# Feed-forward up projections of the second block: the high and low activations in one product of 512 columns

## The chip, the core and the metric

The kernel runs on one core of one Trainium2 chip. The metric is the device time of one execution in microseconds (us), the median over several executions. TensorE (PE) multiplies matrices into PSUM banks; VectorE (DVE) and ScalarE (ACT) work elementwise between PSUM and SBUF; POOL (GpSimd) hardly works in the stage told of here; SP issues the transfers from HBM. PE's weight loads are shown as an engine of their own, PEld. Each engine carries out its instructions in program order and waits where an instruction asks for a semaphore's value.

## The reference, cut to what matters

Two transformer-like blocks run one after the other on 256 tokens of 1024 features. The second block has two layers, and each ends with a gated feed-forward network:

```
def swiglu_ffn(x, w_in, w_out):
    gu = x @ w_in
    g, u = gu[..., :D_FF_2], gu[..., D_FF_2:]
    return (jax.nn.silu(g) * u) @ w_out

def second_block(...):
    ...
    for l in range(DEPTH):
        ...
        h = h + rms_norm_2(mixed, norm_mix_post[l])
        f = swiglu_ffn(rms_norm_2(h, norm_ffn_pre[l]), w_ffn_in[l], w_ffn_out[l])
        h = h + rms_norm_2(f, norm_ffn_post[l])
```

DEPTH is 2 and D_FF_2 is 2816, so that w_in has 5632 columns. All is in 32-bit floats.

## The kernel before, in words

Features lie on the 128 partitions and tokens along the free axis. PE multiplies in a shortened 32-bit format (fp32r), so every operand is split into a high part that the format holds and a low part, the rest: x = x_hi + x_lo and w = w_hi + w_lo. A product is then three matmuls for each of its 8 slices of 128 features (k): w_hi with x_hi, w_hi with x_lo, w_lo with x_hi, all added up in one PSUM bank (`split_product`, lines 386 to 388).

The weights come as tiles of 128x1024 (512 KB). Each tile passes through four steps: SP loads it into `ring` (4 slots), ACT copies it to `weights_hi` (`split_hi`, line 329, 4 slots), DVE subtracts to get `weights_lo` (`split_lo`, line 336, 4 slots), and PE multiplies with it. AHEAD is 4: when PE has finished tile t, ACT may split tile t+4 into the slot that came free, then DVE, and PE needs it three tiles later. SP loads tile t+8 once DVE has made the low part of tile t+4.

Class `Ffn` (line 2961) is one feed-forward network. Its up stage, `self.up`, has 44 tiles, in turn a block of g (even tiles) and the block of u that belongs to it (odd tiles); a block is 128 features of 256 tokens and fills half of a PSUM bank, and four banks are used in turn (0 to 3). The first three tiles are multiplied together, slice by slice, as the slices of x become ready; the others one after the other. When an even tile t is done, DVE multiplies the bank with `rstd` (line 3005), and ACT takes silu of that (line 2993). When the odd tile t+1 is done, DVE multiplies that silu with the bank (line 3012), rounds the result to `hidden_hi` (line 3014) and subtracts to get `hidden_lo` (line 3016). The order on each engine is written out by hand in `walk`: per tile DVE does its `empty` first and then `split_lo` of tile t+4, and ACT does `split_hi` of tile t+4 first and then its `empty` (`late=True`).

The down stage follows with 8 blocks of three tiles, over 8, 8 and 6 slices of the hidden features. Its third tile reads the last six of the 22 blocks of hidden features, and PE waits for them at that point (`ready`, semaphore `ffn_values`).

The rest (norms, attention, the recurrence, the first block) is not touched by the change.

## Time and profile before

| what | value |
|---|---|
| median of 3 executions | 1867.08 us (1863.0 to 1868.79) |
| the profiled execution's own time | 1865.92 us |
| its span in the trace | 1864.0 us |
| busy share: PE, PEld, DVE, ACT, POOL | 96%, 84%, 65%, 47%, 8% |
| mean granted clock of TensorE | 0.985 of full speed |
| first up stage, second up stage, about | 1330 to 1462 us, 1658 to 1792 us of the span |

The busy shares are means over the whole program, whose stages have different limits. What the change is worth is read from the two up stages and from the start of the down stage behind each.

### The profile page before, as it was taken

Reading aid. Unit: us, or ns where it says so; the run is one execution under the profiler, and the core shown is the slowest. Engines: PE = TensorE matmul, PEld = TensorE weight load, DVE = VectorE, ACT = ScalarE, POOL = GpSimd, SP = SyncE. Lnnn points to the kernel's source line nnn. Section 1 sums busy time; section 2 is a strip of 40 time slices with the busy share of each in tenths; the row PEclk is TensorE's granted clock in tenths of the full one; section 3 lists DMA queues with packets and bytes.
Section 4 is the critical chain, followed back from the end, with each engine's and each line's share of the span. In section 5 each row is a group of like instructions: output and inputs, shape, how many; then the busy total and the mean of one; then the engine's idle time right before and its main releaser. Section 6 shows DMA issues by size and latency. Waiting matters only on the chain.

```text
span 1864.0 us, 38942 instructions
## 1 busy us (share of the span) xinstructions
PE 1782.8 (96%) x15448; PEld 1570.3 (84%) x15448; DVE 1204.5 (65%) x1947; ACT 878.2 (47%) x1463; POOL 144.2 (8%) x133
## 2 busy tenths in 40 slices
PE   6999999999999999999999999999999999899997
PEld 3784677788888878777888999999899998689997
DVE  3787864786678675434556775577676556757653
ACT  3426633542143235455444664457644463464443
POOL 0002002000000100023431000100100000010000
PEclk9999989999999999999999999999999999899999
DMA  8664013365555523210005555534365644036563
GB/s 328 226 231 144 1 47 120 112 195 173 169 168 164 163 93 128 83 51 5 4 14 163 159 180 188 185 126 147 123 200 182 177 151 139 1 102 204 183 175 104
DMA packets 71038, 256.68 MB, mean 138 GB/s; under 512 B 7552, under 2 KB 11520, under 8 KB 69760
## 3 DMA queue, kind: packets, MB, share of 16 engines
q1 hardware_dynamic: 70912, 254.87, 41.9%
q8 instruction: 95, 1.56, 0.4%
q14 instruction: 31, 0.25, 0.0%
HBM read 253.79 MB, written 1.05 MB: 137 GB/s over the span
## 4 chain that ended last, share of the span: by engine, by line
PE 86%; DVE 6%; ACT 4%; issue 2%; DMA 1%; SPq 0%; POOL 0%; DVEq 0%; ACTq 0%; POOLq 0%
PE bank L386 24%; PE bank L388 23%; PE bank L387 23%; PE bank L378 2%; PE bank L2085 1%; DMA arena<-ada_w 1%; ACT weights_hi L329 1%; PE bank L1071 1%; PE bank L2110 1%; DVE weights_lo L336 1%; PE bank L2090 1%; PE bank L1056 1%; PE bank L405 1%; DVE a L2383 1%; ACT arena L2275 1%
## 5 line engine op out<-in xcount | busy, mean ns | idle before, releaser
L386 PE MATMUL bank<-x_hi,weights_hi 128*128 128x256 f32 (+1 forms) x2008 | 638.5, 318 | 24.9 <-DVE x_lo L424 6.3
L388 PE MATMUL bank<-x_hi,weights_lo 128*128 128x256 f32 (+1 forms) x2008 | 628.6, 313 | 0.0
L387 PE MATMUL bank<-x_lo,weights_hi 128*128 128x256 f32 (+1 forms) x2008 | 628.5, 313 | 0.0
L336 DVE TENSOR_TENSOR weights_lo<-ring,weights_hi 128x1024 fp32r<-128x1024 f32 x374 | 458.5, 1228 | 225.6 <-ACT weights_hi L329 222.6
L329 ACT ACTIVATE weights_hi<-ring 128x1024 fp32r<-128x1024 f32 x374 | 393.0, 1055 | 406.1 <-PE bank L388 404.5
L386 PEld LDWEIGHTS bank<-x_hi,weights_hi 128*128 128x128 f32 x2008 | 385.5, 192 | 59.9 <-issue 24.3
L387 PEld LDWEIGHTS bank<-x_lo,weights_hi 128*128 128x128 f32 x2008 | 386.0, 192 | 22.7 <-issue 1.7
L388 PEld LDWEIGHTS bank<-x_hi,weights_lo 128*128 128x128 f32 x2008 | 385.5, 192 | 21.7
L388 PE MATMUL bank<-hidden_hi,weights_lo 128*128 128x256 f32 (+1 forms) x864 | 271.7, 314 | 0.0
L386 PE MATMUL bank<-hidden_hi,weights_hi 128*128 128x256 f32 (+1 forms) x864 | 271.7, 314 | 0.0
L387 PE MATMUL bank<-hidden_lo,weights_hi 128*128 128x256 f32 (+1 forms) x864 | 271.7, 314 | 0.0
L386 PEld LDWEIGHTS bank<-hidden_hi,weights_hi 128*128 128x128 f32 x864 | 164.8, 191 | 10.0
L387 PEld LDWEIGHTS bank<-hidden_lo,weights_hi 128*128 128x128 f32 x864 | 164.8, 191 | 10.0
L388 PEld LDWEIGHTS bank<-hidden_hi,weights_lo 128*128 128x128 f32 x864 | 164.8, 191 | 9.9
L493 POOL TENSOR_TENSOR a<-a 128x512 f32<-128x512 f32 (+1 forms) x24 | 35.2, 1467 | 716.3 <-ACT a L486 542.2
L1593 ACT ACTIVATE tmp<-bank 128x512 f32<-128x512 f32 (+1 forms) x64 | 31.4, 490 | 121.9 <-PE bank L388 118.5
L493 POOL TENSOR_TENSOR mix<-mix 128x256 f32<-128x256 f32 x24 | 24.0, 998 | 513.9 <-ACT mix L486 513.3
L2275 ACT ACTIVATE arena<-bank 128x512 f32<-128x512 f32 x80 | 42.3, 600 | 44.0 <-PE bank L2090 43.9
L1492 DVE SCALAR_TENSOR_TENSOR h<-bank,mod,h 128x256 f32 (+1 forms) x64 | 28.7, 480 | 52.3 <-PE bank L388 52.3
L1613 DVE TENSOR_TENSOR a<-tmp 128x512 f32<-128x512 f32 (+1 forms) x64 | 35.7, 557 | 30.0 <-ACT tmp L1593 30.0
L683 DVE SCALAR_TENSOR_TENSOR tmp<-a 128x1024 f32<-128x1024 f32 x32 | 39.6, 1237 | 18.5 <-DMA a<-ada_t 17.9
L405 PE MATMUL bank<-tables 128*128 128x256 f32 x204 | 48.7, 391 | 2.3 <-ACT mix L1875 2.3
(384 smaller groups left out, 2183.3 us busy)
## 6 DMA issues: line engine op xcount, KB each, us to landing
ring<-mlp_w SPq DMA_DIRECT2D x128, 512.0 KB, 4.2
ring<-w_ffn_in SPq DMA_DIRECT2D x88, 512.0 KB, 3.3
a<-ada_t SPq DMA_DIRECT2D x32, 512.0 KB, 3.4
mix<-ada_t SPq DMA_DIRECT2D x32, 512.0 KB, 4.1
ring<-w_ffn_out SPq DMA_DIRECT2D x32, 512.0 KB, 3.5
ring<-gdn_w_in SPq DMA_DIRECT2D x24, 512.0 KB, 3.3
ring<-even_w_in SPq DMA_DIRECT2D x18, 512.0 KB, 5.0
arena<-ada_w SPq DMA_DIRECT2D x4, 2048.0 KB, 22.6
```

What stands on the lines that cost most here:

```text
L329: nc.scalar.activation(w_hi[:, g % AHEAD, :], ring[:, g % RAW, :], ACT.Copy).then_inc(hi_done[g % AHEAD].sem, 1)
L336: nc.vector.tensor_tensor(w_lo[:, g % AHEAD, :], ring[:, g % RAW, :], w_hi[:, g % AHEAD, :].bitcast(F32), ALU.subtract).then_inc(lo_done[g ...
L378: last = pe.matmul(dst, lhs(k), rhs(k), start=start and k == 0, stop=stop and k == nk - 1)
L386: pe.matmul(dst, lhs[0](k), rhs[0](k), start=start and k == 0, stop=False)
L387: pe.matmul(dst, lhs[0](k), rhs[1](k), start=False, stop=False)
L388: last = pe.matmul(dst, lhs[1](k), rhs[0](k), start=False, stop=stop and k == nk - 1)
L405: pe.matmul(bank[b][:, 0:2 * P].rearrange("p (o c) -> p o c", o=2), ident, still, start=True, stop=True)
L493: nc.gpsimd.tensor_tensor(self.sq(0), self.sq(0), self.sq(k), ALU.add).then_inc(squares_added.sem, 1)
L683: ins = nc.vector.scalar_tensor_tensor(out=(unread, w)[z], in0=w, scalar=1.0, in1=conditions(x)[:, z, :], op0=ALU.mult, op1=ALU.mult, accu ...
L1593: nc.scalar.activation(tmp[:, u, 0:self.w], up.lin.bank(b)[:, 0:self.w], ACT.Relu).then_inc(relus.sem, 1)
L1613: nc.vector.tensor_tensor(a[:, u, 0:self.w], tmp[:, u, 0:self.w], tmp[:, u, 0:self.w], ALU.mult)\
L2275: ins = nc.scalar.activation(QX[:, z, c].rearrange("p m n -> p (m n)"), bank_of(p, z, c)[:, :], ACT.Copy)
```

## The change

`x_hi` and `x_lo` become the two halves of one tensor, `x_parts`, in the same place of SBUF. In the up stages of `Ffn` the matmul of `w_hi` takes both halves at once, 512 columns, and writes the whole bank: the half with index 0 gets w_hi x_hi, the half with index 1 gets w_hi x_lo. The matmul of `w_lo` with x_hi adds 256 columns to the half with index 0. A slice thus has two matmuls, of 512 and of 256 columns, and not three of 256. The two halves then have to be added: when a tile is done, ACT copies the half with index 1 to SBUF (`a[:, 4 + b]`, new line 3012 after `split_hi` of the tile's step), and DVE adds the half with index 0 to it in place (new line 3028). What read the bank before (lines 3005 and 3012 before, 3031 and 3037 now) reads that sum. The semaphores count the added steps: `ffn` three per pair of tiles (copy, silu, copy), `ffn_values` four (add, add, hidden_hi, hidden_lo).

```diff
--- before.py
+++ after.py
@@ -205,8 +205,8 @@
             pass
         hid_hi = sb("hidden_hi", [P, HIDDEN], F32R)
         hid_lo = sb("hidden_lo", [P, HIDDEN], F32R)
-        x_hi = sb("x_hi", [P, KB, T], F32R)
-        x_lo = sb("x_lo", [P, KB, T], F32R)
+        x_parts = sb("x_parts", [P, 2, KB, T], F32R)
+        x_hi, x_lo = x_parts[:, 0], x_parts[:, 1]
 
         STRIP = 32
         ada_at = 2 * HIDDEN - KB * STRIP - 512
@@ -380,6 +380,15 @@
 
         def split_product(pe, dst, lhs, rhs, nk, start=True, stop=True, before=None):
 
+            if len(rhs) == 3:
+                for k in range(nk):
+                    ends = stop and k == nk - 1
+                    if not ends:
+                        last = pe.matmul(dst, lhs[0](k), rhs[2](k), start=start and k == 0, stop=False)
+                    last = pe.matmul(dst[:, 0], lhs[1](k), rhs[0](k), start=False, stop=False)
+                    if ends:
+                        last = pe.matmul(dst, lhs[0](k), rhs[2](k), start=False, stop=True)
+                return last
             for k in range(nk):
                 if before is not None:
                     before(k)
@@ -429,6 +438,12 @@
 
         def split_x(width, start=0):
             return tuple((lambda k, x=x: x[:, k, start:start + width]) for x in (x_hi, x_lo))
+
+        def split_x_beside():
+            return split_x(LAT) + ((lambda k: x_parts[:, :, k, 0:LAT]),)
+
+        def beside(n):
+            return bank[n][:, :].rearrange("p (s t) -> p s t", s=2)
 
 
         class Norm:
@@ -1387,6 +1402,11 @@
                 self.lin = Linear(evac, nblocks, banks, first)
                 assert n % body == 0 and body % AHEAD == 0 and self.blocks % banks == 0
 
+            def out(self, n):
+
+                return self.lin.bank(n)[:, 0:self.width] if len(self.x) == 2 else \
+                    self.lin.bank(n)[:, :].rearrange("p (s t) -> p s t", s=2)
+
             def done(self, n):
 
                 return n * (UNITS * self.per) + UNITS * (self.tiles.first + self.per)
@@ -1397,7 +1417,7 @@
                 self.tiles.wait(pe, t, None if body is None else (body, self.body))
                 if part == 0:
                     self.lin.free(pe, n, None if body is None else body * self.blocks)
-                split_product(pe, self.lin.bank(n)[:, 0:self.width], self.tiles.parts(t),
+                split_product(pe, self.out(n), self.tiles.parts(t),
                               tuple((lambda k, x=x: x(k0 + k)) for x in self.x), nk, start=part == 0, stop=part + 1 == self.per)\
                     .then_inc(block_done.sem, UNITS)
 
@@ -1408,7 +1428,7 @@
                     for t in range(FIRST):
                         self.tiles.wait(pe, t)
                         self.lin.free(pe, t)
-                last = split_products(pe, [self.lin.bank(n)[:, 0:self.width] for n in range(FIRST)],
+                last = split_products(pe, [self.out(n) for n in range(FIRST)],
                                       [self.tiles.parts(n) for n in range(FIRST)], self.x, x.nk, lambda k: x.ready(pe, k),
                                       x.order[begun:end], x.order[0], x.order[-1])
                 if end == x.nk:
@@ -2965,20 +2985,20 @@
                 self.pre = Deferred(vector("norm_ffn_pre_2")[:, l * KB:(l + 1) * KB], slice(0, LAT))
                 w = d["w_ffn_in_2"][l]
 
-                self.up = Projection(None, whole(), 2 * F2B, LAT, split_x(LAT), evac_dve, banks=4)
+                self.up = Projection(None, whole(), 2 * F2B, LAT, split_x_beside(), evac_dve, banks=4)
                 self.up.tiles.place = lambda i, t: dyn(w, i * 2 + (t // 2 + F2B * (t % 2)))
                 self.down = Projection(lambda n, r: dyn(d["w_ffn_out_2"][l], n, r[0], r[1]), whole(F2B), KB, LAT,
                                        tuple((lambda k, x=x: x[:, k, :]) for x in hid_b), evac_act, body=3 * AHEAD, first=6)
                 self.down.lin.before = None
                 self.post = Post(self.down, vector("norm_ffn_post_2")[:, l * KB:(l + 1) * KB], tmp[:, 0, LAT:T])
-                self.silus, self.values = B["ffn"].take(F2B), B["ffn_values"].take(2 * F2B)
+                self.silus, self.values = B["ffn"].take(3 * F2B), B["ffn_values"].take(4 * F2B)
 
             def pe(self, pe):
                 self.up.pe(pe, self.pre, lambda: self.pre.norm.pe_sums(pe))
 
                 def ready(part):
                     k0, nk = self.down.rows[part]
-                    pe.wait_ge(B["ffn_values"].sem, self.values + 2 * (k0 + nk))
+                    pe.wait_ge(B["ffn_values"].sem, self.values + 4 * (k0 + nk))
                 self.down.pe(pe, ready=ready)
                 self.post.pe_sums(pe)
 
@@ -2987,8 +3007,10 @@
                 self.pre.norm.act_root(act)
 
                 def empty(i, n, b):
+                    u = b // 2
+                    act.wait_ge(block_done.sem, self.up.done(n))
+                    nc.scalar.activation(a[:, 4 + b, 0:LAT], beside(b)[:, 1], ACT.Copy).then_inc(B["ffn"].sem, 1)
                     if b % 2 == 0:
-                        u = b // 2
                         act.wait_ge(evac_dve.sem, n + (self.up.lin.base + 1))
                         nc.scalar.activation(tmp[:, u, 0:LAT], a[:, 2 + u, 0:LAT], ACT.Silu).then_inc(B["ffn"].sem, 1)
                 self.up.walk(act, split_hi, empty, late=True, apart=1)
@@ -3000,19 +3022,22 @@
 
                 def empty(i, n, b):
                     u = b // 2
-                    dve.wait_ge(block_done.sem, self.up.done(n))
+                    dve.wait_ge(B["ffn"].sem, (i * 2 + u) * 3 + (self.silus + 1 + b % 2 * 2))
+                    low = a[:, 4 + b, 0:LAT]
+                    val, added = B["ffn_values"].sem, (i * 2 + u) * 4 + (self.values + 1 + b % 2)
+                    nc.vector.tensor_tensor(low, low, beside(b)[:, 0], ALU.add).then_inc(val, 1)
+                    dve.wait_ge(val, added)
                     if b % 2 == 0:
-                        nc.vector.tensor_tensor(a[:, 2 + u, 0:LAT], bank[b][:, 0:LAT], rstd[:, 0:LAT], ALU.mult)\
+                        nc.vector.tensor_tensor(a[:, 2 + u, 0:LAT], low, rstd[:, 0:LAT], ALU.mult)\
                             .then_inc(evac_dve.sem, 1)
                         return
                     j = i * 2 + u
-                    at, val = bass.ds(j, 1), B["ffn_values"].sem
+                    at = bass.ds(j, 1)
                     hi, lo = (x[:, at, :].rearrange("p o t -> p (o t)") for x in hid_b)
-                    dve.wait_ge(B["ffn"].sem, j + (self.silus + 1))
-                    nc.vector.tensor_tensor(a[:, u, 0:LAT], tmp[:, u, 0:LAT], bank[b][:, 0:LAT], ALU.mult).then_inc(evac_dve.sem, 1)
+                    nc.vector.tensor_tensor(a[:, u, 0:LAT], tmp[:, u, 0:LAT], low, ALU.mult).then_inc(evac_dve.sem, 1)
                     dve.wait_ge(evac_dve.sem, n + (self.up.lin.base + 1))
                     nc.vector.tensor_copy(hi, a[:, u, 0:LAT]).then_inc(val, 1)
-                    dve.wait_ge(val, j * 2 + (self.values + 1))
+                    dve.wait_ge(val, j * 4 + (self.values + 3))
                     nc.vector.tensor_tensor(lo, a[:, u, 0:LAT], hi.bitcast(F32), ALU.subtract).then_inc(val, 1)
                 self.up.walk(dve, split_lo, empty)
                 self.post.dve(dve, x)
```

In the rows of instructions below a row shows the line, the operation, output<-inputs, the output's shape and, in brackets, the semaphores it waits for; `block_done` tells that PE has finished a tile, `evac_dve` that DVE has made the product which ACT's silu or the rounding reads, `b2_ffn` counts ACT's steps and `b2_ffn_values` DVE's.

ACT in the loop of the up stage, one pair of tiles, before:

```order
L329 ACTIVATE weights_hi<-ring 128x1024 [waits block_done]
L2992 ISA
L2993 ACTIVATE tmp<-a 128x256 [waits evac_dve]
L328 REGISTER_ALU [waits weights_here3]
L329 ACTIVATE weights_hi<-ring 128x1024 [waits block_done]
```

And the same pair now:

```order
L329 ACTIVATE weights_hi<-ring 128x1024 [waits block_done]
L3011 ISA
L3012 ACTIVATE a<-bank 128x256 [waits block_done]
L3014 REGISTER_ALU
L3015 ACTIVATE tmp<-a 128x256 [waits evac_dve]
L328 REGISTER_ALU [waits weights_here3]
L329 ACTIVATE weights_hi<-ring 128x1024 [waits block_done]
L3011 ISA
L3012 ACTIVATE a<-bank 128x256 [waits block_done]
```

Each tile has a copy of its bank (line 3012) behind the high part of the tile four further on; in an even tile silu (now line 3015) stands behind that copy, and the next high part behind silu, as before.

DVE at the start of the up stage's loop, one pair of tiles, before:

```order
L3005 TENSOR_TENSOR a<-bank,rstd 128x256 [waits block_done]
L335 REGISTER_ALU
L336 TENSOR_TENSOR weights_lo<-ring,weights_hi 128x1024 [waits weights_hi2]
L3003 ISA
L3011 ISA [waits block_done]
L3012 TENSOR_TENSOR a<-tmp,bank 128x256 [waits b2_ffn]
L3013 REGISTER_ALU
L3014 ISA [waits evac_dve]
L3014 COPY hidden_hi<-a 128x256
L3015 ISA
L3016 REGISTER_ALU [waits b2_ffn_values]
L3016 TENSOR_TENSOR hidden_lo<-a,hidden_hi 128x256
```

And now, up to the second product of the pair:

```order
L3028 TENSOR_TENSOR a<-a,bank 128x256 [waits b2_ffn]
L3029 ISA
L3031 TENSOR_TENSOR a<-a,rstd 128x256 [waits b2_ffn_values]
L335 REGISTER_ALU
L336 TENSOR_TENSOR weights_lo<-ring,weights_hi 128x1024 [waits weights_hi2]
L3025 REGISTER_ALU
L3028 TENSOR_TENSOR a<-a,bank 128x256 [waits b2_ffn]
L3029 REGISTER_ALU
L3037 TENSOR_TENSOR a<-tmp,a 128x256 [waits b2_ffn_values]
L3038 ISA
L3039 ISA [waits evac_dve]
L3039 COPY hidden_hi<-a 128x256
```

An addition (line 3028) stands ahead of each product; it waits for ACT's copy where the product waited for PE, and the product waits for the addition. The low part of tile t+4 (line 336) still stands last in each tile's step.

## Rows read from the trace of the kernel before

**Rows 1.** The page's chain that ended last, shares by engine

```profile
PE 86%; DVE 6%; ACT 4%; issue 2%; DMA 1%; SPq 0%; POOL 0%; DVEq 0%; ACTq 0%; POOLq 0%
```

**Rows 2.** The two up stages: length, busy time by engine, clock, DMA

```profile
1344.00:1464.80 120.80, 120.79 (x1005) 120.69 (x1006) 84.98 (x131) 53.19 (x66) 0.00 (x0) 1.00 0.58 188
...
1668.00:1790.00 122.00, 121.56 (x1012) 120.67 (x1011) 84.08 (x130) 55.20 (x70) 0.00 (x0) 1.00 0.55 179
```

**Rows 3.** TensorE's timeline, matmuls of 256 and of 512 columns: start, duration, engine, line

```profile
599.63 0.39 PE L387 MATMUL bank<-hidden_lo,weights_hi 128*128 128x512 f32 x1
...
607.79 0.39 PE L387 MATMUL bank<-hidden_lo,weights_hi 128*128 128x512 f32 x1
...
1379.79 0.28 PE L388 MATMUL bank<-x_hi,weights_lo 128*128 128x256 f32 x1
...
1384.83 0.28 PE L388 MATMUL bank<-x_hi,weights_lo 128*128 128x256 f32 x1
```

**Rows 4.** First weight loads of tiles 4 and 5 in the first up stage

```profile
1344.00 0.19 PEld L386 LDWEIGHTS bank<-x_hi,weights_hi 128*128 128x128 f32 x1 [0.64 <-issue]
...
1347.05 0.19 PEld L386 LDWEIGHTS bank<-x_hi,weights_hi 128*128 128x128 f32 x1
```

**Rows 5.** ScalarE's timeline in the first up stage

```profile
1341.57 1.04 ACT L329 ACTIVATE weights_hi<-ring 128x1024 fp32r<-128x1024 f32 x1
...
1342.63 1.28 ACT L2993 ACT_TABLE_LOAD   x1
...
1343.92 0.42 ACT L2993 ACTIVATE tmp<-a 128x256 f32<-128x256 f32 x1
...
1351.20 0.42 ACT L2993 ACTIVATE tmp<-a 128x256 f32<-128x256 f32 x1 [1.60 <-DVE a L3005]
...
1351.53 1.04 ACT L329 ACTIVATE weights_hi<-ring 128x1024 fp32r<-128x1024 f32 x1
...
1358.87 1.06 ACT L329 ACTIVATE weights_hi<-ring 128x1024 fp32r<-128x1024 f32 x1 [1.82 <-PE bank L388]
...
1359.83 0.40 ACT L2993 ACTIVATE tmp<-a 128x256 f32<-128x256 f32 x1
```

**Rows 6.** VectorE's timeline in the first up stage

```profile
1342.65 1.23 DVE L336 TENSOR_TENSOR weights_lo<-ring,weights_hi 128x1024 fp32r<-128x1024 f32 x1 [0.19 <-ACT weights_hi L329]
...
1348.31 0.41 DVE L3012 TENSOR_TENSOR a<-tmp,bank 128x256 f32<-128x256 f32 x1
...
1348.86 0.29 DVE L3014 CAST hidden_hi<-a 128x256 f32 x1
...
1349.28 0.43 DVE L3016 TENSOR_TENSOR hidden_lo<-a,hidden_hi 128x256 f32 x1
...
1349.62 1.22 DVE L336 TENSOR_TENSOR weights_lo<-ring,weights_hi 128x1024 fp32r<-128x1024 f32 x1
...
1350.75 0.42 DVE L3005 TENSOR_TENSOR a<-bank,rstd 128x256 f32<-128x256 f32 x1
...
1359.96 1.23 DVE L336 TENSOR_TENSOR weights_lo<-ring,weights_hi 128x1024 fp32r<-128x1024 f32 x1 [0.66 <-ACT weights_hi L329]
```

**Rows 7.** ScalarE by line and shape, readers of half a bank

```profile
L2691 ACT ACTIVATE a<-bank,vectors 128x256 f32<-128x256 f32 x32 | 15.2, 475 | 0.0
...
L486 ACT ACTIVATE mix<-bank 128x256 f32<-128x256 f32 x32 | 12.4, 387 | 32.5 <-PE bank L388 32.5
```

**Rows 8.** Waits in the second up stage: total us, times, longest us

```profile
DVE hidden_hi L3014 <- DVE a L3012: 1.8, 11, 0.2
```

**Rows 9.** Second up stage: a low part, the high part reusing its ring slot

```profile
1676.92 1.21 DVE L336 TENSOR_TENSOR weights_lo<-ring,weights_hi 128x1024 fp32r<-128x1024 f32 x1
...
1683.86 1.06 ACT L329 ACTIVATE weights_hi<-ring 128x1024 fp32r<-128x1024 f32 x1 [1.51 <-DMA ring<-w_ffn_in]
```

**Rows 10.** Border to the first down stage: the last hidden_lo, the third down tile

```profile
1460.74 0.42 DVE L3016 TENSOR_TENSOR hidden_lo<-a,hidden_hi 128x256 f32 x1
...
1465.23 0.28 PE L386 MATMUL bank<-hidden_hi,weights_hi 128*128 128x256 f32 x1
```

## The prediction, made before the changed kernel was run

> **What bounds the kernel now.** I read the chain of work that ended last first: PE holds 86% of it [rows 1]. That is a mean, so I then took the busy time of the two up stages alone: in the first, PE is busy for 120.79 of 120.80 us at the full granted clock, which is 2.4 GHz, DVE for 84.98 and ACT for 53.19 [rows 2]. The up stages are bound by PE. The timeline of PE gives the price of a matmul as the distance of two starts, not as its length, since matmuls overlap: 42 of 256 columns from 1379.79 to 1384.83, 0.120 us each; 36 of 512 columns (of a stage of the first block) from 599.63 to 607.79, 0.2267 us each [rows 3]. Columns at 2.4 GHz would be 0.1067 and 0.2133, so each matmul pays 0.0133 besides, whatever its width. A tile of 24 matmuls is 2.88 us, a pair (an even and an odd tile) 5.76.
>
> DVE and ACT have slack in this mean, but the reader should look at the one place where they have none. Tile 4 needs the high and low part made after tile 0; PE's first weight load of tile 4 has 0.64 us of idle time before it, and starts at 1344.00 [rows 4], 0.12 after that low part (1342.65 and 1.23 long, [rows 6]). So each up stage begins with ACT and DVE late, and before the change they catch up.
>
> **What the change takes from PE.** Per slice one 0.0133 goes: 0.2267+0.120=0.3467 instead of 0.360, 0.107 per tile, 5.55 us per pair. For 88 tiles that is 9.4 us. I see no row with the two widths in turn; bounds are no saving at all (5.76) and no fixed cost at all (16 times 0.320, 5.12 us per pair). I take 5.55, since both widths pay the same 0.0133.
> The Trainium skill (TensorE: Matmul & The Clock Gate, "Back-to-back issue gap") puts the distance of isolated matmuls at the columns over 2.4 GHz plus 2.5 ns, which speaks against the change: it would save 0.02 us per tile, an estimate of 1.8 us for 88 tiles. The trace differs from it, with 13.3 ns here.
>
> **What it adds.** Per tile, ACT copies half a bank and DVE adds 128x256. ACT's other readers of half a bank take 0.387 us on average, or 0.475 where they scale by a vector [rows 7]; the copy has no vector, so I take 0.38, its bounds are these two. The addition reads a bank and SBUF as line 3012 does, 0.41 to 0.42, and the product behind it reads SBUF alone as line 3016 does, 0.42 to 0.43: no difference to speak of [rows 6]. The added busy time per pair is about 0.8 us on each of the two engines. DVE alone would bear it: per pair 2 additions with the wait of the next instruction for them (0.56 each), product 0.34, product with wait 0.56, rounding with wait 0.42, hidden_lo 0.34, two low parts at 1.14 make 5.06 us, under 5.55.
>
> But the steps now wait for each other in turn. In an even tile DVE's addition waits for ACT's copy, ACT's silu for DVE's product, and behind silu in ACT's queue stand the high part of the next step and the copy of the odd tile; behind DVE's addition of the odd tile stand the product, hidden_hi, hidden_lo and the low part that PE needs. Once ACT and DVE are late, one pair of tiles takes one round of this loop, whatever PE does. The round, by starts:
> - even addition to product: an instruction of 0.41 and the one that waits for it, 1348.31 to 1348.86 [rows 6], 0.55 to 0.56; I take 0.56.
> - product 0.42 long, and silu 0.03 after its end (1350.75 [rows 6], 1351.20 [rows 5]): 0.45.
> - silu to the next high part: 1351.20 to 1351.53 [rows 5], 0.33.
> - high part to copy: as from 1358.87 to 1359.83 [rows 5], 0.96.
> - copy 0.38, and DVE 0.03 after ACT's end (1358.87 plus 1.06, then 1359.96 [rows 5, 6]): 0.41.
> - odd addition to product 0.56, product to rounding 0.56.
> - rounding to hidden_lo: 1348.86 to 1349.28, 0.42; hidden_lo to the low part: to 1349.62, 0.34; low part to the next even addition: to 1350.75, 1.13 to 1.14 [rows 6].
> The sum is 5.73 us per pair. That is 0.18 above PE's new pair: PE then waits for the low part of every odd tile, and nearly its whole gain per tile goes into that wait. Other waits are shorter: an even tile's low part ends 2.12 after its addition (0.56+0.34+1.22) and frees a ring slot, and the high part that reuses the slot starts about 2.6 and one round after that addition (behind the odd tile's copy), so a transfer has 6.2 us; the longest case I see before, with ACT kept waiting by the transfer, took 5.7 (1676.92 plus 1.21, to 1683.86 [rows 9]).
>
> **The start.** The first three tiles are bound by PE; their 8 slices cost 3 times 0.0133 less each, so the high part for tile 4 starts 0.32 earlier, at 1341.25 instead of 1341.57 [rows 5]. Then, with the steps above: copy 1342.21, addition 1342.62, product 1343.18, low part at 1343.52 (it stood behind one DVE step before, now behind the copy and two), done 1344.74, PE 0.12 later at 1344.86: 0.86 late against 1344.00 [rows 4]. ACT loads silu's table (1.28 [rows 5]) behind the copy, about 1342.61 to 1343.89, so silu starts at 1343.90, as before; then high part 1344.23, copy 1345.19, addition 1345.60, product 1346.16, rounding 1346.72, hidden_lo 1347.14, low part 1347.48, next even addition 1348.62. From there it is 5.73 us per pair, and never less than PE could use, so nothing is caught up.
>
> **The end.** Tile 42's addition is 20 pairs on: 1348.62 + 114.60 = 1463.22. Tile 43's addition comes 2.71 later (0.56+0.45+0.33+0.96+0.41), the last hidden_lo 1.54 after that and takes 0.42: done 1467.89. Before it was done at 1461.16 and nobody waited, as the third tile of the down stage began at 1465.23 [rows 10]. Now that tile waits: weights at 1468.01, and with the 0.10 by which a tile's first matmuls run slower after a wait (tile 5 loads at 1347.05 [rows 4], and 41 tiles of 2.88 from there end at 1465.13, not 1465.23) 1468.1. That is 2.9 us later, and behind it the down stage is PE's own again and makes up nothing. The second network has the same steps and much the same busy times [rows 2], so 5.8 us in all.
>
> The profiled execution took 1865.92 us, its span 1864.0; the sum makes 1871.7 of that. Its time lies 1.2 below the median of the three runs shown, 1867.08, and on that I forecast **1872.9 us**, 0.31% slower.
>
> **The rivals.** I call faster or slower what differs by over 0.3%, 5.6 us here, about what a measurement of this kernel can tell from no change.
> 1. The round is shorter, 5.55 to 5.68, say by quicker waits than I read. At 5.62 both networks gain 20 times 0.11 twice, 4.4, on the forecast: 1868.5; at 5.55 the end is 0.7 earlier than before, 1865.7. For it: DVE's own 5.06. Against: each link has a row. No change to be told. 0.22.
> 2. The loop does not bind at all (not slower; decided where a round falls below 5.55, or where ACT finds the high part's slot ahead of silu). PE is then 0.86 late at the start and gains 0.107 in each of 40 tiles, 3.4 us per network: 1860.3. For it: ACT is busy for under half of the stage [rows 2]. Against: both engines are late from tile 4 on, so that ACT's idle time lies in front of silu where it can't be used, as 1.60 us did before while DVE was late [rows 5]. 0.08.
> 3. The round is longer: the copy at 0.475 (0.09 more), and each of three waits of DVE for itself 0.02 more, as in the second network, where 11 of the waits of rounding for the product are 1.8/11=0.16 idle and not 0.14 [rows 8]. That is 5.88, 20 times 0.15 more at the end of each: 1878.9. 0.17.
> 4. The wide matmul saves nothing: PE's pair stays at 5.76, the start is 1.18 late, and the last hidden_lo comes 0.32 later than forecast, 1873.5: within the forecast's case.
>
> By the Trainium skill's 2.5 ns the start would be 0.06 earlier, not 0.32, an estimate of 0.5 us over both networks; the loop hides the rest.
>
> **How the numbers follow.** The forecast (a round of 5.68 to 5.80, 1870.9 to 1875.7) has 0.53, rival 1 0.22, rival 2 0.08, rival 3 0.17. The range takes in the forecast and rivals 1 and 3: 1865.0 to 1879.0, and leaves 0.08 and some tail out. The bound of 0.3%, 1872.7, lies in the middle of the forecast's case: I give 0.31 of its 0.53 to slower, with rival 3 0.48; the other 0.22 with rival 1 0.44 to no change; faster is 0.08.
>
> **What the profile after would show.** PE's starts in the up stages 0.2267 and 0.120 apart; PE waiting for line 336 some 0.1 to 0.2 us ahead of each odd tile, about 3.5 us per network; even additions 5.73 us apart from the third tile on; ACT idle ahead of silu in each pair, ended by DVE's product, and no longer idle for PE; weight load of tile 4 near 1344.9; a wait of 1.5 us or so for the last hidden_lo ahead of the third down tile. Wrong it is if the even additions follow PE (5.55 apart, ACT's high part ended by PE): then rival 2. If they are 5.8 or more apart, a link is mis-sized, and the row shows which.

## The result, and the profile after

In the first six runs of each the changed kernel took 1861.29 us in the median (1860.52 to 1864.34), the kernel before 1868.97: a ratio of 0.9965, 95% interval 0.995 to 0.998, faster where I had forecast slower. Timed again later, with 12 runs beside 29 of the kernel before, it took 1862.27 against 1863.9: 0.9993 (0.9981 to 1.0005), no change that can be told. The two up stages together gain 1.32 and 1.38 us in its two traces (table below); why the first runs show more is the first experiment.

The chain that ended last, by engine:

```profile
PE 85%; DVE 7%; ACT 5%; issue 2%; DMA 1%; SPq 0%; POOL 0%; DVEq 0%; ACTq 0%; POOLq 0%
```

The two up stages from their fifth tile on: length, busy time of PE, PEld, DVE, ACT, POOL, granted clock, DMA share, GB/s:

```profile
1344.37:1464.80 120.43, 119.54 (x694) 104.65 (x695) 100.28 (x174) 62.86 (x109) 0.00 (x0) 1.00 0.58 186
1668.00:1790.00 122.00, 119.52 (x695) 104.57 (x695) 101.81 (x176) 64.48 (x111) 0.00 (x0) 1.00 0.57 183
```

As in [rows 1, 2], PE bounds the stage, now with a third fewer matmuls. Its timeline shows the waits and the price of a tile (start, duration; L390 is the last matmul of a tile, of tiles 4, 5 and 43 here):

```profile
1344.37 0.50 PE L387 MATMUL bank<-x_parts,weights_hi 128*128 128x512 f32 x1 [1.59 <-DVE weights_lo L336]
...
1347.03 0.40 PE L390 MATMUL bank<-x_parts,weights_hi 128*128 128x512 f32 x1
1348.31 0.49 PE L387 MATMUL bank<-x_parts,weights_hi 128*128 128x512 f32 x1 [0.89 <-DVE weights_lo L336]
...
1348.64 0.28 PE L388 MATMUL bank<-x_parts,weights_lo 128*128 128x256 f32 x1
...
1350.38 0.28 PE L388 MATMUL bank<-x_parts,weights_lo 128*128 128x256 f32 x1
...
1350.96 0.40 PE L390 MATMUL bank<-x_parts,weights_hi 128*128 128x512 f32 x1
...
1458.11 0.40 PE L390 MATMUL bank<-x_parts,weights_hi 128*128 128x512 f32 x1
1458.34 0.28 PE L395 MATMUL bank<-hidden_hi,weights_hi 128*128 128x256 f32 x1
```

Only tiles 4 and 5 wait. From 1350.96 to 1458.11 stand 38 tiles of 2.82, so a slice is 0.3525 us and a pair 5.64; within tile 5, behind its wait, a slice is 0.348 (1348.64 to 1350.38, five).

This trace reaches the stage 0.50 earlier than the trace of before (a low part ahead of it: 1281.53, before 1282.03). Its weight load of tile 4, 1344.36, is therefore 1344.86 on that clock, and tile 5's, 1348.30, is 1348.80: late by 0.86 and by 1.75 against [rows 4]. How tile 4 comes to its time, on ACT and then on DVE:

```profile
1340.87 1.05 ACT L329 ACTIVATE weights_hi<-ring 128x1024 fp32r<-128x1024 f32 x1
```

```profile
1342.21 0.42 DVE L3028 TENSOR_TENSOR a<-a,bank 128x256 f32<-128x256 f32 x1 [0.79 <-ACT a L3012]
1342.67 0.42 DVE L3031 TENSOR_TENSOR a<-a,rstd 128x256 f32<-128x256 f32 x1
1343.01 1.22 DVE L336 TENSOR_TENSOR weights_lo<-ring,weights_hi 128x1024 fp32r<-128x1024 f32 x1
```

One pair on DVE, and the same pair on ACT:

```profile
1370.08 0.41 DVE L3028 TENSOR_TENSOR a<-a,bank 128x256 f32<-128x256 f32 x1
1370.53 0.43 DVE L3031 TENSOR_TENSOR a<-a,rstd 128x256 f32<-128x256 f32 x1
1370.87 1.22 DVE L336 TENSOR_TENSOR weights_lo<-ring,weights_hi 128x1024 fp32r<-128x1024 f32 x1
1372.66 0.42 DVE L3028 TENSOR_TENSOR a<-a,bank 128x256 f32<-128x256 f32 x1 [0.57 <-ACT a L3012]
1373.12 0.42 DVE L3037 TENSOR_TENSOR a<-tmp,a 128x256 f32<-128x256 f32 x1
1373.68 0.29 DVE L3039 CAST hidden_hi<-a 128x256 f32 x1
1374.10 0.42 DVE L3041 TENSOR_TENSOR hidden_lo<-a,hidden_hi 128x256 f32 x1
1374.44 1.22 DVE L336 TENSOR_TENSOR weights_lo<-ring,weights_hi 128x1024 fp32r<-128x1024 f32 x1
1375.58 0.41 DVE L3028 TENSOR_TENSOR a<-a,bank 128x256 f32<-128x256 f32 x1
```

```profile
1370.99 0.42 ACT L3015 ACTIVATE tmp<-a 128x256 f32<-128x256 f32 x1 [2.65 <-DVE a L3031]
1371.31 1.04 ACT L329 ACTIVATE weights_hi<-ring 128x1024 fp32r<-128x1024 f32 x1
1372.26 0.36 ACT L3012 ACTIVATE a<-bank 128x256 f32<-128x256 f32 x1
```

The loop is there: silu waits 2.65 for DVE's product, the odd addition waits for the copy. But a round is 5.50 us (1370.08 to 1375.58), shorter than PE's 5.64, and stays so to the end of the stage (16 rounds of silu from 1370.99 to 1458.90, 5.49 each). So the loop, late at the start, gains 0.14 us per pair on PE and catches up: near the end ACT's high part of odd tiles waits for PE. The last hidden_lo is done at 1462.44, before the third down tile needs it: 1458.34, where the down stage begins, plus two tiles of 2.88 is 1464.10.

```profile
1455.72 1.06 ACT L329 ACTIVATE weights_hi<-ring 128x1024 fp32r<-128x1024 f32 x1 [0.68 <-PE bank L390]
...
1458.90 0.42 ACT L3015 ACTIVATE tmp<-a 128x256 f32<-128x256 f32 x1 [1.85 <-DVE a L3031]
```

```profile
1462.01 0.43 DVE L3041 TENSOR_TENSOR hidden_lo<-a,hidden_hi 128x256 f32 x1
```

### The profile page after: what moved, and what is told of

Its sections match the earlier page's. It is cut to its first block, busy times and chain, and to the rows that moved or that the text cites. A ratio compares the mean times of both kernels' runs of the same rounds, so it can differ in the third digit from the quotient of the medians.

```text
span 1858.8 us, 37840 instructions
## 1 busy us (share of the span) xinstructions
PE 1772.5 (95%) x14744; PEld 1528.0 (82%) x14744; DVE 1235.8 (66%) x2035; ACT 898.8 (48%) x1551; POOL 145.6 (8%) x133
## 4 chain that ended last, share of the span: by engine, by line
PE 85%; DVE 7%; ACT 5%; issue 2%; DMA 1%; SPq 0%; POOL 0%; DVEq 0%; ACTq 0%; POOLq 0%
PE bank L395 19%; PE bank L397 19%; PE bank L396 19%; PE bank L387 7%; PE bank L388 4%; PE bank L378 2%; DMA arena<-ada_w 1%; PE bank L2105 1%; PE bank L390 1%; ACT weights_hi L329 1%; PE bank L1086 1%; PE bank L2130 1%; DVE weights_lo L336 1%; PE bank L2110 1%; ACT arena L2295 1%
## 5 line engine op out<-in xcount | busy, mean ns | idle before, releaser
L395 PE MATMUL bank<-x_parts,weights_hi 128*128 128x256 f32 (+1 forms) x1304 | 436.6, 335 | 20.3 <-DVE x_parts L433 6.3
L396 PE MATMUL bank<-x_parts,weights_hi 128*128 128x256 f32 (+1 forms) x1304 | 428.7, 329 | 0.0
L397 PE MATMUL bank<-x_parts,weights_lo 128*128 128x256 f32 (+1 forms) x1304 | 428.5, 329 | 0.0
L395 PEld LDWEIGHTS bank<-x_parts,weights_hi 128*128 128x128 f32 x1304 | 249.3, 191 | 52.2 <-issue 17.7
L396 PEld LDWEIGHTS bank<-x_parts,weights_hi 128*128 128x128 f32 x1304 | 249.5, 191 | 22.8 <-issue 1.7
L397 PEld LDWEIGHTS bank<-x_parts,weights_lo 128*128 128x128 f32 x1304 | 249.4, 191 | 21.7
L387 PE MATMUL bank<-x_parts,weights_hi 128*128 128x512 f32 x616 | 221.8, 399 | 8.7 <-DVE weights_lo L336 5.0
L388 PE MATMUL bank<-x_parts,weights_lo 128*128 128x256 f32 x704 | 184.3, 281 | 0.0
L387 PEld LDWEIGHTS bank<-x_parts,weights_hi 128*128 128x128 f32 x616 | 115.9, 188 | 35.7 <-issue 10.8
L388 PEld LDWEIGHTS bank<-x_parts,weights_lo 128*128 128x128 f32 x704 | 133.1, 189 | 8.2 <-issue 0.8
L3015 ACT ACTIVATE tmp<-a 128x256 f32<-128x256 f32 x44 | 18.4, 419 | 105.7 <-DVE a L3031 105.6
```

Of the source, the lines that this page charges most:

```text
L387: last = pe.matmul(dst, lhs[0](k), rhs[2](k), start=start and k == 0, stop=False)
L388: last = pe.matmul(dst[:, 0], lhs[1](k), rhs[0](k), start=False, stop=False)
L395: pe.matmul(dst, lhs[0](k), rhs[0](k), start=start and k == 0, stop=False)
L396: pe.matmul(dst, lhs[0](k), rhs[1](k), start=False, stop=False)
L397: last = pe.matmul(dst, lhs[1](k), rhs[0](k), start=False, stop=stop and k == nk - 1)
```

## The experiments

To tell a stage's gain from what varies elsewhere, I measure each up stage between two low parts of line 336 that every kernel has: the 209th and the 277th of the 374 for the first stage with its first down tiles, the 309th and the 357th for the second. For the changed kernel, timed again, the first pair is:

```profile
1282.35 1.22 DVE L336 TENSOR_TENSOR weights_lo<-ring,weights_hi 128x1024 fp32r<-128x1024 f32 x1
...
1490.02 1.23 DVE L336 TENSOR_TENSOR weights_lo<-ring,weights_hi 128x1024 fp32r<-128x1024 f32 x1 [1.65 <-ACT weights_hi L329]
```

| kernel | first stage, us | second, us | both against before | median, us | ratio to before, 95% |
|---|---|---|---|---|---|
| before, its first trace | 208.32 | 147.66* | | 1868.97 | |
| before, run again | 208.33 | 146.19 | 0 | 1862.79 | 0.9997 (0.9984 to 1.0011) |
| changed | 207.68 | 145.52 | -1.32 | 1861.29 | 0.9965 (0.995 to 0.998) |
| changed, run again | 207.66 | 145.48 | -1.38 | 1862.27 | 0.9993 (0.9981 to 1.0005) |
| contiguous | 207.71 | 145.52 | -1.29 | 1861.02 | 0.9986 (0.9974 to 0.9998) |
| wide_only | 205.75 | 145.08* | -5.16 | 1861.91 | 0.9984 (0.9972 to 0.9997) |
| halves | 210.01 | 147.87 | +3.36 | 1866.90 | 1.0017 (1.0004 to 1.0031) |
| long_round | 212.36* | 150.15* | +5.0 | 1869.03 | 1.0018 (1.0004 to 1.0032) |
| low_first | 229.37* | 167.09* | about +39 | 1905.41 | 1.0225 (1.021 to 1.024) |
| silu_later | 207.32 | 145.11 | -2.09 | 1862.59 | 0.9989 (0.9975 to 1.0003) |
| silu_later_low_first | 206.24 | 145.63* | -4.12 | 1862.33 | 0.9987 (0.9976 to 0.9998) |
| bank_by_addition | 205.78 | 143.69 | -5.05 | 1859.09 | 0.9985 (0.997 to 1.0) |

With a star, PE ran 3.4 us at the stage's start at 1.2 GHz; a second stage with it is compared with 147.66. No trace of before has a star in the first stage, so for long_round and low_first twice the second stage's difference is counted (2.49 and 19.43; low_first ran 3.4 us more at 1.2 GHz at the end of that stretch, hence "about"). Runs of one row were timed beside before on the same chip; medians of different rows are from different chips. The rows of the first trace and of "changed" stand for 6 executions, low_first for 5, the others for 12. One execution of silu_later took 9774.67 us; why is not known, and its ratio leaves it out.

**before_again: the kernel before, unchanged.** 

> The kernel before, unchanged, for its granted clocks. The profiled executions differ by 5.2 us of span, of which the two up stages explain about 1.25. Theory A: the rest is a granted clock that differs between the two kernels in every execution, in the stretches at half clock that the trace of before shows at about 1530 (3.4 us), 1588 (13.7 us) and 1659 (3.4 us), of which the changed kernel has only the middle one with 6.8 us. Then the new executions have mean clocks at or under 0.986 (changed kernel: 0.988 to 0.990), spans of 1862 to 1869, and the new trace shows those stretches again. Theory B: the difference was chance of two executions. Then mean clocks up to 0.989 or 0.990 occur here too, and with them spans of 1860 or less.

Theory B holds. Its clocks were 0.985 to 0.991 and its times 1857.85 to 1869.07; with 35 runs beside it, those at 0.985 took 1864.1 to 1869.1, those at 0.991 1857.9 to 1860.8. Where the two traces of before differ is the second block's attention and the stage start behind it (columns as above):

```profile
1530.00:1650.00 120.00, 112.06 (x743) 95.31 (x743) 81.79 (x152) 59.85 (x143) 8.90 (x15) 0.93 0.23 76
1650.00:1664.00 14.00, 12.06 (x73) 10.97 (x72) 9.83 (x18) 9.82 (x24) 0.74 (x1) 0.88 0.34 108
```

```profile
1530.00:1650.00 120.00, 109.64 (x766) 94.19 (x767) 84.17 (x157) 63.19 (x150) 9.70 (x16) 0.99 0.24 80
1650.00:1664.00 14.00, 12.06 (x88) 10.43 (x87) 10.56 (x18) 8.46 (x21) 0.00 (x0) 1.00 0.22 71
```

From the 277th to the 309th low part the kernel before took 161.05 us in its first trace (clock 0.95 in that stretch) and 157.06 run again (0.99); the changed kernel 158.75. So of the 5.2 us between the first two spans, 1.32 is the change, as the up stages show it; of the larger rest 2.3 lie in this stretch and 1.5 at the starred start of the second up stage, where the granted clock differs, as it does between executions of one kernel. **changed_again** asked the same of the changed kernel:

> The changed kernel once more, unchanged, timed more often and beside many runs of the kernel before on the same chip. Theory A: its up stages give 0.65 us each and nothing else of it differs, the other part of its first result being stretches at half clock that come and go between executions of either kernel: 1.3 us below the kernel before, a ratio of about 0.9993 with an interval that may reach 1. Theory B: something of the change outside the up stages gives 5 us, as in the first six runs: ratio 0.9965 again, some 6.5 us.

0.9993, as theory A had it (to the last digit by luck, as the interval is 0.0024 wide); the interval leaves theory B out.

**wide_only** and **halves** do one part of the change each.

```diff
-                    act.wait_ge(block_done.sem, self.up.done(n))
-                    nc.scalar.activation(a[:, 4 + b, 0:LAT], beside(b)[:, 1], ACT.Copy).then_inc(B["ffn"].sem, 1)
...
-                    nc.vector.tensor_tensor(low, low, beside(b)[:, 0], ALU.add).then_inc(val, 1)
-                    dve.wait_ge(val, added)
...
+                        nc.vector.tensor_tensor(a[:, 2 + u, 0:LAT], bank[b][:, 0:LAT], rstd[:, 0:LAT], ALU.mult)\
```

> Only the wide matmuls are kept: VectorE reads the bank half of the high activations as in the kernel before, with no copy and no addition. It leaves out the product of high weights and low activations of the two up projections. TensorE's tile should be 2.82 us (before 2.88) with no loop between ScalarE and VectorE, and no late start: 44 tiles x 0.06 x 2 stages = 5.3 us less than before, about 1863.5 us. That is 4.0 us better than the 1.25 us that the two stages of the changed kernel gave, if the copies and additions cost what I read from their start (1.76 us at the sixth tile, in each stage). Rival: the gain of the changed kernel outside the stages (about 4 us, at half clock before) comes with the wide matmuls, and then this run is at 1859 to 1860; second rival: the start is not the price of the copies, and then it is at the changed kernel's 1861.3.

```diff
-                    ends = stop and k == nk - 1
...
+                    if start and k == 0:
+                        pe.matmul(dst, lhs[0](k), rhs[2](k), start=True, stop=False)
+                    else:
+                        pe.matmul(dst[:, 0], lhs[0](k), rhs[0](k), start=False, stop=False)
+                        pe.matmul(dst[:, 1], lhs[0](k), rhs[1](k), start=False, stop=False)
+                    last = pe.matmul(dst[:, 0], lhs[1](k), rhs[0](k), start=False, stop=stop and k == nk - 1)
```

> Only the evacuation is kept: three matmuls of 256 columns as before (the wide one stays in the first slice of each tile alone, since it opens both bank halves), with the copies of ScalarE and the additions of VectorE as in the changed kernel. TensorE's pair should be about 5.75 us, above the 5.50 us of the round of ScalarE and VectorE, so that the round costs nothing but its late start: about 1.9 us at the sixth tile of each stage, less 38 tiles x 0.007 in each, so about 1.6 per stage and 3.2 in all: 1872 us. Rival: the evacuation costs nothing at the stage's end, since the stage's tail is shorter or the start is caught up, 1868 to 1869; second rival: the higher granted clock outside the stages comes with the evacuation, and then it is under 1868 even so.

In the stages both came as expected: wide_only 2.58 less in each, halves 1.68 more in each, with tile 4 of halves waiting as in the changed kernel (1.51 for 1.59):

```profile
1347.14 0.49 PE L386 MATMUL bank<-x_parts,weights_hi 128*128 128x512 f32 x1 [1.51 <-DVE weights_lo L336]
```

So the change is a saving of 5.2 and a price of 3.4 to 3.8, and most of the price is paid at the start of each stage, where tile 5 is 1.75 late. The whole times were forecast from the first median of before, 1868.97, and came out lower than written, as before itself took 1862.88 beside these runs: halves is 4.02 over that, at clocks like those of before, so that its 1866.90 does not speak for its second rival. The median of wide_only is only 0.97 under it: its executions had clocks of 0.982 to 0.989. Its three at 0.989 took 1858.28 to 1860.20, where 15 of before at 0.989 have a median of 1862.67. Whether wide matmuls bring the lower clock or chance did is open; its trace has the stretch from the 277th to the 309th low part at 161.12, like the first trace of before, which is without the change.

**contiguous: the low activations behind the high ones.**

```diff
-            return split_x(LAT) + ((lambda k: x_parts[:, :, k, 0:LAT]),)
+            return ((lambda k: x_hi[:, k, 0:LAT]), (lambda k: x_hi[:, k, LAT:T]),
+                    (lambda k: x_hi[:, k, 0:T].rearrange("p (s t) -> p s t", s=2)))
...
+                                    low=lambda k: x_hi[:, k, LAT:T])
```

> The changed kernel with the low activations stored right behind the high ones, so that the moving operand of the wide matmul is one run of 512 columns where the changed kernel's has two runs of 256 far apart. Nothing else is moved. If the two runs cost the 0.006 us by which a slice is longer than I had put it (0.3525 instead of 0.3467), a pair falls from 5.64 to 5.55 us, still above the round of 5.50, and each stage gives about 1.8 us: 1857.7 us. Rival: a slice takes 0.3525 us whatever the layout, and the time is that of the changed kernel, 1861.3.

The rival came: 21 tiles take 59.22 us, 2.82 each, as in the changed kernel.

```profile
1399.66 0.40 PE L390 MATMUL bank<-x_parts,weights_hi 128*128 128x512 f32 x1
...
1458.88 0.40 PE L390 MATMUL bank<-x_parts,weights_hi 128*128 128x512 f32 x1
```

**long_round: the link that I had mis-sized, put back.**

```diff
                     dve.wait_ge(val, added)
+                    dve.wait_ge(block_done.sem, self.up.done(n))
```

> The changed kernel with a second wait, satisfied long before, ahead of each of VectorE's two products, so that the wait on the addition becomes an instruction of its own instead of being carried by the product. If that is what made the link from addition to product 0.45 us and not 0.56, both links of a pair grow by 0.11 us and the round from 5.50 to 5.72 us. That is above the 5.64 us of TensorE's pair, so the loop that I had forecast binds: additions 5.72 us apart, TensorE waits for the low part of the weights in every pair, the third down tile of each stage waits for the last hidden_lo, and each stage ends 2.5 to 3 us later than in the kernel before, some 5 to 6 us in all (changed kernel: 1.3 us earlier), with the last rows of the stage showing TensorE waiting. Rival: the link doesn't depend on how the wait is written, or TensorE's pair stays the bound: within 1 us of the changed kernel.

It came as forecast, not as the rival had it: DVE's addition to product is 0.55 and 0.56, the round 5.70, PE's pair 5.71 (19 pairs from 1353.37 to 1461.85), and the last hidden_lo keeps PE waiting.

```profile
1396.20 0.41 DVE L3028 TENSOR_TENSOR a<-a,bank 128x256 f32<-128x256 f32 x1
1396.75 0.42 DVE L3032 TENSOR_TENSOR a<-a,rstd 128x256 f32<-128x256 f32 x1
...
1398.88 0.42 DVE L3028 TENSOR_TENSOR a<-a,bank 128x256 f32<-128x256 f32 x1 [0.57 <-ACT a L3012]
1399.44 0.42 DVE L3038 TENSOR_TENSOR a<-tmp,a 128x256 f32<-128x256 f32 x1
...
1401.90 0.41 DVE L3028 TENSOR_TENSOR a<-a,bank 128x256 f32<-128x256 f32 x1
```

```profile
1353.37 0.40 PE L390 MATMUL bank<-x_parts,weights_hi 128*128 128x512 f32 x1
...
1461.85 0.40 PE L390 MATMUL bank<-x_parts,weights_hi 128*128 128x512 f32 x1
```

A wait of PE in that run (what for, us in total, times, longest), which the changed kernel does not have:

```profile
PE bank L395 <- DVE hidden_lo L3042: 1.4, 1, 1.4
```

silu_later, told of below, shows the same side by side: its even product waits for the addition alone and starts 0.45 behind it, its odd product waits for silu besides and starts 0.54 behind it (1373.20 to 1373.74).

Two satisfied waits per pair cost 6.3 us in the stages against the changed kernel; against before the kernel is 5.1 slower by the medians, 3.4 by the ratio.

**low_first: DVE's low part ahead of the tile's addition.**

```diff
-                self.up.walk(dve, split_lo, empty)
+                self.up.walk(dve, split_lo, empty, late=True)
```

> The changed kernel with VectorE's order turned round in the up stages: the low part of the weights four tiles ahead comes before the addition and product of a tile, not behind them. Worked out from the rows of the changed kernel: the low part of the fifth tile's weights starts at the end of its high part, 1341.95 instead of 1343.01, so that tile starts at about 1343.2 instead of 1344.37; the sixth's high part still follows the first silu, which follows the first product, now 0.9 us later: low part from about 1345.35, tile at about 1346.6 instead of 1348.31. That is 1.7 us per stage, so 3.4 us under the changed kernel and 4.7 under the kernel before, if the start is what ate the gain of the wide matmuls. Rival: the round grows with it, since the addition now stands behind the low part, and what the start gives is lost to waits later in the stage: no better than the changed kernel.

A miss, and a far one: 41.5 us slower. I had counted the start alone. With the low part first, both low parts of a pair lie inside the loop, and a round is 6.37 us (silu 1372.64 to 1379.01), above PE's pair:

```profile
1372.64 0.42 ACT L3015 ACTIVATE tmp<-a 128x256 f32<-128x256 f32 x1 [3.56 <-DVE a L3031]
...
1379.01 0.42 ACT L3015 ACTIVATE tmp<-a 128x256 f32<-128x256 f32 x1 [3.51 <-DVE a L3031]
```

```profile
1374.04 1.23 DVE L336 TENSOR_TENSOR weights_lo<-ring,weights_hi 128x1024 fp32r<-128x1024 f32 x1 [1.44 <-ACT weights_hi L329]
1375.19 0.41 DVE L3028 TENSOR_TENSOR a<-a,bank 128x256 f32<-128x256 f32 x1
...
1376.97 1.22 DVE L336 TENSOR_TENSOR weights_lo<-ring,weights_hi 128x1024 fp32r<-128x1024 f32 x1
1378.10 0.41 DVE L3028 TENSOR_TENSOR a<-a,bank 128x256 f32<-128x256 f32 x1
```

The rounds explain some 12 of the 19.4 us in each stage (20 times 6.37 less the 5.76 of before). Most of the rest is a wait of PE for the last hidden_lo, of the same length in both stages:

```profile
PE bank L395 <- DVE hidden_lo L3041: 4.9, 1, 4.9
```

**silu_later: the loop cut.** ACT issues silu one tile later, and DVE waits for it ahead of the odd tile's product instead of its addition (that part of the edit is left out here).

```diff
-                    if b % 2 == 0:
-                        act.wait_ge(evac_dve.sem, n + (self.up.lin.base + 1))
+                    if b % 2 == 1:
+                        act.wait_ge(evac_dve.sem, n + self.up.lin.base)
...
```

> The changed kernel with one edit: ScalarE issues the silu of a pair one tile later, behind the copy of the odd tile. VectorE keeps its order (addition and product, then the low part). The loop is cut, and the sixth tile's high part no longer stands behind the first silu. If the start was what ate the gain: the fifth tile starts as in the changed kernel (its low part still stands behind the first addition and product), the sixth 0.46 us earlier (its low part at 6.5 instead of 6.96 us past 1340), so 1.1 us per stage under the kernel before and 2.2 in all, 0.9 better than the changed kernel. Rival: the loop itself, though shorter than TensorE's pair, cost the changed kernel time later in the stage, and then this run gives as much as the run with the low part first besides, 4.1 us in the stages.

2.09 less in the stages for 2.2 expected. The rival, 4.1, fell: the loop, as long as it is shorter than PE's pair, costs nothing but the start.

**silu_later_low_first** has both edits.

> As the run with the low part first, and ScalarE issues the silu of a pair one tile later, behind the copy of the odd tile, so that its high parts and copies no longer stand behind a wait for VectorE: the loop is cut. The sixth tile's high part then ends at about 1343.2 and its low part at 1345.1, ahead of need, so that only the fifth tile waits (0.6 us), the stage starts 0.3 us earlier than in the kernel before and gains 40 times 0.06 us: 2.7 us per stage, 5.4 under the kernel before, which is what the wide matmuls alone gave in the stages of their trace (2.6 each). Rival: the silu, now between copy and high part of later tiles, makes VectorE's odd product late, and the last hidden_lo with it: then no more than the run with the low part first.

4.12 in the stages, short of 5.4: with the loop cut the low part may stand first, but tile 4 now waits 1.24 for its bank, which the first product frees, where I had forecast 0.6:

```profile
1344.99 0.50 PE L387 MATMUL bank<-x_parts,weights_hi 128*128 128x512 f32 x1 [1.24 <-DVE a L3031]
```

**bank_by_addition** keeps both edits and lets the addition free the bank (the product counts in `ffn_values` instead, and silu waits for that).

```diff
-                    nc.vector.tensor_tensor(low, low, beside(b)[:, 0], ALU.add).then_inc(val, 1)
+                    nc.vector.tensor_tensor(low, low, beside(b)[:, 0], ALU.add).then_inc(evac_dve.sem, 1)
...
```

> As the run with the silu later and the low part first, and VectorE's addition, not the product behind it, tells TensorE that a bank is free. In that run the fifth tile waited 1.2 us for the first product, since the bank is reused after four tiles. The addition ends 0.45 us earlier, so the fifth tile starts 0.45 us earlier in each stage: 2.5 us per stage under the kernel before, 5.0 in all, 0.9 better than that run at the same granted clock. Rival: the low part of the weights was ready no earlier than the product, and the fifth tile waits for that instead: no change from that run.

```profile
1347.93 0.50 PE L387 MATMUL bank<-x_parts,weights_hi 128*128 128x512 f32 x1 [0.78 <-DVE a L3028]
```

The wait fell from 1.24 to 0.78, and the stages gain 5.05 for 5.0 expected: nearly all that wide_only gave, with the whole computation kept. Its median is 5.3 us under before (1864.4), the ratio of runs 0.9985, its interval just reaching 1. In the stages it is 3.7 better than the changed kernel.

## Why the prediction was wrong, step by step

- **The start** came out to the digit, but by luck: tile 4 at 1344.86 for 1344.86 forecast, 0.86 late, tile 5 at 1348.80 (by the forecast's low part of 1347.48, with 1.22 and 0.12, 1348.82). Two misses cancel in it. On the clock of before the high part for tile 4 starts at 1341.37 (1340.87 plus 0.50), only 0.20 earlier than before and not 0.32, so that the addition is at 1342.71 for 1342.62 forecast; and the product follows it by 0.46, not 0.56. The links product to silu (0.46), silu to high part (0.32), high part to copy (0.95), rounding, hidden_lo and low part (0.42, 0.34, 1.14), and copy to DVE (0.40) were right within 0.01.
- **"Even addition to product ... 0.56", and the odd one, failed.** They take 0.45 and 0.46. I took the price from 1348.31 to 1348.86 [rows 6], product to rounding, where the wait stands in an instruction of its own ahead of the rounding (line 3014, ISA, in the order shown ahead); the product carries its wait itself, which that order also showed (line 3031). The Trainium skill (Perfetto Trace Analysis, "Identifying Dependency Chains") says that an instruction that waits on several engines may have instructions put ahead of it that carry the additional waits. The trace of long_round agrees: a second wait, for PE, made both links 0.55 to 0.56. Why the rounding has such an instruction for its one wait, these runs don't show. With 0.21 less in the two links and 0.02 in the others the round is 5.50, on the other side of PE's pair, and the forecast's 0.18 us of waiting per pair is gone. That was the condition of rival 2.
- **PE's pair of 5.55** was mis-sized: 5.64. The sum 0.2267+0.120 holds behind a wait (0.348 per slice) but not in the steady stream (0.3525). So rival 2's 1860.3 was too low as well: it counted 0.86 late and 0.107 per tile; in truth tile 5 is 1.75 late and 39 tiles gain 0.06 each, 2.34, so 0.6 per stage (measured 0.66), not 3.4. That the first six runs, 1861.29, lie so near to 1860.3 is luck.
- **The end**, 1.5 us of waiting for the last hidden_lo, fell with the round; in long_round, with the round restored, it is there (1.4).
- **The sum** was 7.1 us off in the stages (+5.8 forecast, -1.3 measured). Against the first six runs it was 11.6 off; the rest, as far as the traces show it, is granted clock outside the loops of the up stages. Six runs of this kernel told less than the 0.3% I had put: they gave 0.9965 where more gave 0.9993.

## What to carry to other kernels

In these runs a loop between two engines cost nothing beyond its late start as long as its round was shorter than the bound engine's (5.50 against 5.64), and the bound engine fell into its step where it was longer (5.70, 6.37): here 0.2 us in a round of 5.5 decided the sign. So price each link by a row whose wait is written the same way (carried by the instruction, or in one of its own), and count every instruction of the loop before moving one. Where an evacuation grows, look at the start of the stage, and free a bank at its last reader, not at the end of the work on it.

## What the runs showed of the hardware

A matmul of 512 columns and one of 256 in turn take 0.348 us together right behind a wait and 0.3525 in the steady stream, with one run of columns or two (contiguous); three of 256 columns keep 0.36 throughout. The cause is open. An instruction of DVE that carries its wait for the one before it (128x256, 0.41 to 0.42 long) starts 0.45 to 0.46 us after that one's start; with the wait in an instruction of its own it is 0.55 to 0.56. The kernel before ran at mean granted clocks of 0.983 to 0.992 from one execution to the next, worth some 10 us; in its two traces much of the difference lies in the second block's attention, where PE stands idle for 8 to 10 of 120 us. What decides it in a given execution these runs don't show.
